# The next layer's RMSNorm moved into the output projection, by token block; conv output weights loaded ahead

## The edit

The output projection of the conv layer now goes block by block of tokens, with all eight feature tiles in each block; so does that of the last head in the retention layer. Behind each block the next layer's RMSNorm of that block is issued (behind the last layer, the final norm), with the next layer's modulation. The norm at the start of a layer stays only in layer 0. As all eight weight tiles of the conv output are needed in every block, they get a place each: four in the two WB buffers, two in a free part of AR, two in the WA buffers; six are loaded from behind the LayerNorm statistics, ahead of the gate weights in GpSimd's queue, and two after the gate matmuls.

```diff
--- before.py
+++ after.py
@@ -417,24 +417,39 @@
                     [("XT", kt, bi), rsk, ("GM", cur["l"]), "PRM"], [tk])
                 outfun(kt, tmp, tk)
 
+        def rms_to_HT_blk(bi):
+            t0, n = BLKS[bi]
+            cj = 0 if bi < 2 else 1
+
+            def outf(kt, tmp, tk):
+                act(HT[:, kt, t0:t0 + n], tmp[:, :n], AF.Identity, [tk, ("MOD", cur["l"])], [("HT", kt, bi)],
+                    bias=SHc(kt, cj), scale=1.0)
+
+            rms_block(bi, lambda kt: GMS[cur["l"]][:, kt, cj:cj + 1], outf)
+
         def rms_to_HT():
-            for bi, (t0, n) in enumerate(BLKS):
-                cj = 0 if bi < 2 else 1
-
-                def outf(kt, tmp, tk, t0=t0, n=n, cj=cj, bi=bi):
-                    act(HT[:, kt, t0:t0 + n], tmp[:, :n], AF.Identity, [tk, ("MOD", cur["l"])], [("HT", kt, bi)],
-                        bias=SHc(kt, cj), scale=1.0)
-
-                rms_block(bi, lambda kt, cj=cj: GMS[cur["l"]][:, kt, cj:cj + 1], outf)
-
-        def final_norm():
+            for bi in range(3):
+                rms_to_HT_blk(bi)
+
+        def final_norm_blk(bi):
             yv = yT_d.rearrange("(kt p) t -> p kt t", p=128)
             o_, _w = POFF["fng"]
-            for bi, (t0, n) in enumerate(BLKS):
-                def outf(kt, tmp, tk, t0=t0, n=n, bi=bi):
-                    dma("sp", yv[:, kt, t0:t0 + n], tmp[:, :n], f"y{tk[1]}", reads=[tk], is_output=True)
-
-                rms_block(bi, lambda kt: PRM[:, o_ + kt:o_ + kt + 1], outf)
+            t0, n = BLKS[bi]
+
+            def outf(kt, tmp, tk):
+                dma("sp", yv[:, kt, t0:t0 + n], tmp[:, :n], f"y{tk[1]}", reads=[tk], is_output=True)
+
+            rms_block(bi, lambda kt: PRM[:, o_ + kt:o_ + kt + 1], outf)
+
+        def next_rms(bi):
+            l = cur["l"]
+            if l + 1 < n_layers:
+                assert not [p_ for p_ in pending if p_[0] == l + 1]
+                cur["l"] = l + 1
+                rms_to_HT_blk(bi)
+                cur["l"] = l
+            else:
+                final_norm_blk(bi)
 
         def conv_layer(l, j):
             C = AR[:, 0:16 * T].rearrange("p (c t) -> p c t", c=16)
@@ -445,7 +460,8 @@
             isS = P_("isS")
             for i in range(2):
                 s.op("dve", (lambda e, i=i: e.memset(UP[i], 0.0)), writes=[("up", i)])
-            rms_to_HT()
+            if l == 0:
+                rms_to_HT()
             odw, _w = POFF["dw"]
             odwb, _w = POFF["dwb"]
             dma("pool", WA[0][:].rearrange("p w k m -> p (w k m)"), cwin_d[j, 0, :, 0:2048], "wA0",
@@ -541,6 +557,12 @@
                 act(m2[:, :n], m2[:, :n], AF.Sqrt, [m2k], [m2k])
                 s.op("dve", (lambda e, m2=m2, t0=t0, n=n: e.reciprocal(out=RS[:, t0:t0 + n], in_=m2[:, :n])), [m2k], [("RS", bi)])
                 stt(NMR[:, t0:t0 + n], mu[:, :n], -1.0, RS[:, t0:t0 + n], ALU.mult, ALU.mult, [muk, ("RS", bi)], [("NMR", bi)])
+            WT = [(WB[0][:, 0:2048], ("wB", 0)), (WB[0][:, 2048:4096], ("wB", 0)),
+                  (WB[1][:, 0:2048], ("wB", 1)), (WB[1][:, 2048:4096], ("wB", 1)),
+                  (AR[:, 31276:31276 + 2048], ("ARs", 0)), (AR[:, 31276 + 2048:31276 + 4096], ("ARs", 1)),
+                  (WA[0][:].rearrange("p w k m -> p (w k m)"), ("wA", 0)), (WA[1][:].rearrange("p w k m -> p (w k m)"), ("wA", 1))]
+            for ft in range(6):
+                dma("pool", WT[ft][0], cwout_d[j, ft], f"wt{ft}", writes=[WT[ft][1]], mdl=4096)
             olng, _w = POFF["lng"]
             olnb, _w = POFF["lnb"]
             dma("pool", WA[0][:, 0].rearrange("p k m -> p (k m)"), cwin_d[j, 0, :, 2048:3072], "wA0",
@@ -570,17 +592,20 @@
                         tt("dve", o_, a_, b_, ALU.mult, r_, w_)
             o_, a_, b_, r_, w_ = pend_mult.pop(0)
             tt("dve", o_, a_, b_, ALU.mult, r_, w_)
-            for ft in range(8):
-                sl = ft % 2
-                wv = WB[sl][:, 0:2048].rearrange("p (c m) -> p c m", c=16)
-                dma("pool", WB[sl][:, 0:2048], cwout_d[j, ft], f"wB{sl}", writes=[("wB", sl)], mdl=4096)
-                for bi, (t0, n) in enumerate(BLKS):
-                    cj = 0 if bi < 2 else 1
+            for ft in (6, 7):
+                dma("pool", WT[ft][0], cwout_d[j, ft], f"wt{ft}", writes=[WT[ft][1]], mdl=4096)
+            mod_drain(99)
+            for bi, (t0, n) in enumerate(BLKS):
+                cj = 0 if bi < 2 else 1
+                for ft in range(8):
+                    wt, wtk = WT[ft]
+                    wv = wt.rearrange("p (c m) -> p c m", c=16)
                     po, pok = psn()
                     mmg(po[:, :n], [(wv[:, c, :], C[:, c, t0:t0 + n]) for c in range(16)],
-                        [("wB", sl)] + [("C", c, bi) for c in range(16)], [pok])
+                        [wtk] + [("C", c, bi) for c in range(16)], [pok])
                     stt(XT[:, ft, t0:t0 + n], po[:, :n], GTc(ft, cj), XT[:, ft, t0:t0 + n], ALU.mult, ALU.add,
                         [pok, ("MOD", cur["l"]), ("XT", ft, bi)], [("XT", ft, bi)])
+                next_rms(bi)
 
         def ret_layer(l, j):
             R1 = AR[:, 0:4 * T].rearrange("p (r t) -> p r t", r=4)
@@ -901,8 +927,12 @@
                 stage(7)
                 stage(8)
                 wv = WOUT.rearrange("p (c n) -> p c n", c=4)
-                for ft in range(8):
-                    for bi, (t0, n) in enumerate(BLKS):
+                if h == H - 1:
+                    mod_drain(99)
+                order = [(ft, bi) for ft in range(8) for bi in range(3)] if h < H - 1 else [(ft, bi) for bi in range(3) for ft in range(8)]
+                for (ft, bi) in order:
+                    if True:
+                        t0, n = BLKS[bi]
                         cj = 0 if bi < 2 else 1
                         po, pok = psn()
                         nt = n // 128
@@ -912,6 +942,8 @@
                             [("KS", t_) for t_ in range(10)] + [("V", t_) for t_ in range(tt0, tt0 + nt)], [pok])
                         stt(XT[:, ft, t0:t0 + n], po[:, :n], GTc(ft, cj), XT[:, ft, t0:t0 + n], ALU.mult, ALU.add,
                             [pok, ("MOD", cur["l"]), ("XT", ft, bi)], [("XT", ft, bi)])
+                        if h == H - 1 and ft == 7:
+                            next_rms(bi)
 
         ADA0 = AR[:, 0:8 * 3072].rearrange("p (k n) -> p k n", k=8)
         av0 = adaw_d[0].rearrange("(kt p) n -> p kt n", p=128)
@@ -938,7 +970,6 @@
                 pass
             mod_drain(99)
             s.barrier()
-        final_norm()
 
         with nc.Block() as block:
             s.emit(block)
```

## What the kernel has to compute

```python
for i in range(DEPTH):                                    # DEPTH = 4
    j = i // N_MIXERS
    sh_s, sc_s, gt_s = adaln(c[:, None, :], ada_w[i], ada_b[i])
    hs = rms_norm(xs, norm_g[i]) * (1.0 + sc_s) + sh_s    # the same for the context tokens
    if i % N_MIXERS == 0:
        os_ = conv_mixer(hs, ...)       # (u * silu(g)) @ w_out, 2048 -> 1024
    else:
        os_, s = retention_mixer(hs, ...)   # 4 heads; (o * silu(g)) @ w_out, 2048 -> 1024
    xs = xs + gt_s * os_
y_sample = rms_norm(xs, final_norm_g)
```

## Baseline

| | |
|---|---|
| measured runs | 2439.55 and 2720.33 us |
| profiled execution, its own time | 2437.04 us |
| its span, slowest core (all cores) | 2435.5 us (2417.9 to 2435.5) |
| busy TensorE matmul | 1994.1 us, 82% |
| busy VectorE | 1674.8 us, 69% |
| busy ScalarE | 848.9 us, 35% |
| chain that ended last: TensorE, VectorE, ScalarE, DMA | 65%, 11%, 9%, 5% |

### Its profile

One profiled execution on the slowest core, in us unless ns is written; L12 is line 12 of the kernel. 1 busy time (PEld: TensorE's weight loads), 2 busy tenths in 40 slices (PEclk: granted clock), 3 DMA queues, 4 the chain that ended last, 5 costly groups with the idle time before them and its releaser, 6 DMA issues.

```text
span 2435.5 us, 35515 instructions; the slowest of 8 cores (2417.9 to 2435.5 us)
## 1 busy us (share of the span) xinstructions
PE 1994.1 (82%) x10856; PEld 993.3 (41%) x10856; DVE 1674.8 (69%) x3049; ACT 848.9 (35%) x1740; POOL 155.6 (6%) x220
## 2 busy tenths in 40 slices
PE   0499999989748787879858999998993879797975
PEld 0155555444414343434324555553451435353532
DVE  0588888776255757576757888886923676767676
ACT  0500000174155435353542000015705554535353
POOL 0001100000101000100000110000100000000000
PEclk9999999999969898989968999999996889898986
DMA  9144342025414445434312424310442142424132
GB/s 204 22 53 53 37 51 35 10 31 100 64 24 87 113 61 133 50 112 70 98 24 36 53 36 52 44 18 9 65 93 52 27 132 42 128 37 128 29 104 87
DMA packets 148823, 158.60 MB, mean 65 GB/s; under 512 B 80672, under 2 KB 87840, under 8 KB 148256
## 3 DMA queue, kind: packets, MB, share of 16 engines
q0 software_dynamic: 116064, 92.29, 27.0%
q1 hardware_dynamic: 32576, 64.05, 7.5%
HBM read 201.40 MB, written 47.19 MB: 102 GB/s over the span
## 4 chain that ended last, share of the span: by engine, by line
PE 65%; DVE 11%; ACT 9%; issue 8%; DMA 5%; another core or an unknown queue 0%; DVEq 0%; ACTq 0%; POOL 0%; SPq 0%; POOLq 0%
PE ps L317 62%; ACT AR L300 4%; DVE TF L303 2%; DMA ADA<-adaw 2%; DMA AR<-adaw 2%; ACT HT L300 2%; DVE RSB L413 2%; DVE TF L312 2%; ACT TB L300 1%; DVE AR L303 1%; PE ps L408 1%; PE ps L533 1%; DVE SMALL L814 1%; PE ps L321 1%; ACT L300 1%
## 5 line engine op out<-in xcount | busy, mean ns | idle before, releaser
L317 PE MATMUL ps<-AR 128*128 128x512 bf16 (+2 forms) x3968 | 791.5, 350 | 12.7 <-ACT AR L300 6.9
L317 PE MATMUL ps<-HT,WA 128*128 128x512 bf16 (+1 forms) x2688 | 526.0, 353 | 12.8 <-DMA WA<-cwin 6.2
L317 PEld LDWEIGHTS ps<-AR 128*128 128x128 bf16 x3968 | 384.2, 98 | 365.4 <-issue 48.4
L317 PEld LDWEIGHTS ps<-HT,WA 128*128 128x128 bf16 x2688 | 262.6, 100 | 244.8 <-issue 46.7
L312 DVE SCALAR_TENSOR_TENSOR TF<-AR,PRM,TF 128x512 f32<-128x512 bf16 (+1 forms) x480 | 317.8, 662 | 50.8 <-DVE TF L312 0.9
L317 PE MATMUL ps<-WB,HT 128*128 128x512 bf16 x1280 | 301.7, 384 | 3.5 <-DVE TB L303 1.9
L300 ACT ACTIVATE TF<-ps 128x512 f32<-128x512 f32 (+1 forms) x96 | 50.4, 526 | 631.2 <-DVE TF L312 328.5
L312 DVE SCALAR_TENSOR_TENSOR XT<-ps,MOD,XT 128x512 f32<-128x512 f32 (+1 forms) x240 | 153.0, 659 | 143.0 <-PE ps L317 136.7
L408 PE MATMUL ps<-TB,ONESD 128*128 128x512 bf16 (+1 forms) x120 | 59.7, 497 | 166.5 <-ACT TB L300 150.6
L317 PEld LDWEIGHTS ps<-WB,HT 128*128 128x128 bf16 x1280 | 122.2, 99 | 137.6 <-issue 9.6
L300 ACT ACTIVATE AR<-ps,COLS 128x256 bf16<-128x256 bf16 x240 | 113.8, 474 | 181.6 <-PE ps L317 107.3
(11 more groups left out here) (81 smaller groups left out, 1932.9 us busy)
## 6 DMA issues: line engine op xcount, KB each, us to landing
st<-FST SPq DMA_DIRECT2D x160, 256.0 KB, 2.0
ADA<-adaw POOLq DMA_DIRECT2D x72, 256.0 KB, 6.8
WA<-cwin POOLq DMA_DIRECT2D x32, 512.0 KB, 5.8
WB<-rwvg POOLq DMA_DIRECT2D x16, 1024.0 KB, 19.1
WA<-cwin POOLq DMA_DIRECT2D x32, 256.0 KB, 3.9
WB<-cwout POOLq DMA_DIRECT2D x16, 512.0 KB, 5.3
FST<-ext SPq DMA_DIRECT2D x16, 512.0 KB, 11.5
AR<-rwout POOLq DMA_DIRECT2D x8, 1024.0 KB, 12.6
```

Source lines behind the costliest of these rows:

```text
L317: s.op("pe", (lambda e, l=l, r=r, i=i: e.matmul(out, lhsT=l, rhs=r, start=(i == 0), stop=(i == n - 1))), reads, writes, signal=(i == n - 1))
```

## Forecast, written ahead of the run

The prediction took a serial chain of projection, barrier and whole RMSNorm, not TensorE's throughput, as the bound around the change. Savings of 33 + 33 + 9 + 8 = 83 us off 2437 to 2439 gave 2356 us, between 2320 and 2394.

## Measured

Faster: a run takes 1.9% less time than it did.

| | before | after |
|---|---|---|
| measured time (median) | 2439.1 us | 2390.3 us |
| ratio of the two, 95% interval | | 0.9811 [0.9798, 0.9823] |
| span of core 2 | 2435.5 us | 2384.6 us |
| spans of all cores | 2417.9 to 2435.5 us | 2373.0 to 2391.4 us |

The kernel is 1.9% faster; the time lies in the forecast range, 34 us above the likeliest value. The medians take in every execution; in the undisturbed ones alone, from which the ratios are taken, they are 2436.4 and 2390.3 us, 46.1 us apart. The page after is that of core 6, its slowest core; where the two kernels are compared instruction by instruction, both are read on core 2.

A forecast was written before the change was run, and what follows sets the result against it.

The forecast's parts named there:

- the forecast's four gains: Savings at the two conv-to-retention boundaries (33 us each), the retention-to-conv boundary (9 us net) and the final norm (8 us).
- Conv to retention: Conv projection into next layer: exposed norm falls from 54.7 to 21.5 us (3.5 stall, 18 left exposed), saving 33 us, twice.
- Retention to conv: Last head's projection into next conv layer: overlap saves 15 us, less first input weights exposed behind the barrier, 9 us net.
- The final norm: Behind the last retention layer: the same overlap of norm and projection saves about 8 us, less its output waits.
- the loads ahead gain nothing: Conv output weights: prefetch itself gains nothing, as they already arrived under some 8.6 us of matmuls per tile.
- The way to a slower kernel that it feared: Prefetches delay gate weights, later-barrier loads starve each layer's start by 25 us or more: 2450 us; chance of slower 0.03.

## Afterwards

### Why the prediction was right in its direction and 34 us short

The time lies 4 us inside the upper end of the forecast range (2320 to 2394 us), and two of the forecast's four gains turned out to be losses: that the total still fell inside is owed to the width of the range. The forecast gave 0.86 to a gain of more than 2%; the ratio, 0.9811, is a little short of that, though its interval [0.9798, 0.9823] touches it. Single times below are of core 2; a stretch runs between two instructions of VectorE that both kernels have.

**The main cause.** The gain comes from the two boundaries from a conv to a retention layer: there the RMSNorm runs on VectorE and ScalarE while TensorE goes on with the projection's matmuls, and 26.0 and 27.9 us of exposed norm are gone. With the conv layers' part of the change alone the kernel took 2386.3 us (ratio 0.9782), less than the full change's 2390.3 us (0.9811). The retention layers' part alone made it slower (ratio 1.0029), and the loads ahead alone did nothing (0.9998). The order by token block without the norm in it was not run by itself.

**Why one projection can hide a norm and the other cannot.** The busy time of each engine before the change, on core 2, in a conv projection and in that of the last head (stretch, length, then PE, PEld, DVE, ACT, POOL busy in us, granted clock, DMA share, GB/s):

```profile
588.00:655.00 67.00, 66.51 (x372) 36.15 (x370) 15.78 (x24) 0.00 (x0) 4.22 (x6) 1.00 0.36 77
...
1230.00:1250.00 20.00, 20.00 (x97) 9.88 (x95) 14.39 (x23) 2.14 (x7) 0.00 (x0) 0.87 0.00 1
```

In the conv projection VectorE is busy for 15.78 of 67 us and has room for the norm. In the last head's it is busy for 14.39 of 20: adding the results to XT takes nearly as long as the matmuls that make them, so a norm that VectorE must do lengthens this stretch by about its own time. The Trainium skill's page "PSUM — Partial Sum Buffer" (Engine vs sequencer instructions) states that the queues of ScalarE and VectorE are strict FIFO. The trace agrees for VectorE: after the change the updates of block 1 in the last head follow directly on the eight scalings of block 0, and TensorE stands idle 7.31 us meanwhile, until VectorE's update frees a PSUM bank:

```profile
1220.12 5.39 DVE L312 SCALAR_TENSOR_TENSOR TF<-XT,GM,RSB 128x512 f32<-128x512 f32 x8
1225.43 4.03 DVE L312 SCALAR_TENSOR_TENSOR XT<-ps,MOD,XT 128x512 f32<-128x512 f32 x6
...
1226.32 4.67 PE L317 MATMUL ps<-AR 128*128 128x512 bf16 x12 [7.31 <-DVE XT L312]
```

**Conv to retention, forecast 33 us each, measured 26.0 and 27.9.** The forecast counted 73.2 us from the old end of the projection (654.5 us) to the next layer's first long piece of matmuls in the chain of waits (727.7), and 40 us of that left after the change: 21.5 of norm and 18.5 of decay tables. The 40 us came out: counted from the first update of XT, VectorE's first product of the next layer now stands 39.9 us behind the place where the projection used to end (105.5 against 65.7 us). That is luck in part, since two errors cancel: the projection ends 12.0 us later, not 3.5 (the statistics matmuls of blocks 0 and 1 take 3.9 us each in it, and TensorE stands idle for 2.35), and 10.0 us of norm lie behind it, not 18. What was mis-sized is the 73.2 us. VectorE, which then works without a gap until 729 us, had begun the next layer's first product at 720.33, and TensorE had done 40 matmuls of that stage before, beneath the last block's norm:

```profile
713.88 9.24 PE L317 MATMUL ps<-HT,WA 128*128 128x512 bf16 x40
```

Only 65.8 us could be cut, so the saving was put 7.4 us too high at this boundary; the stretch from the first update of XT to that product shrank by 26.0 us, from 131.5 to 105.5.

**Retention to conv, forecast 9 us, measured a loss of 3.3.** From the last head's first update to the last write of HT the stretch fell from 66.2 to 56.3 us: the overlap gave 9.9 us, not 15. Then 13.2 us were lost behind the barrier, not 6: from the last write of HT to the first conv result it went from 17.3 to 30.5 us. With the first input weights loaded ahead of the barrier this piece was 24.5 us, so the exposed load is 6 us of the 13.2, as forecast. The other 7 us stayed with the load away. They are work that used to run beneath the norm: before, 40 input matmuls had started ahead of the last block's scaling (1294.19); now all of them start behind the barrier.

```profile
1290.91 9.15 PE L317 MATMUL ps<-HT,WA 128*128 128x512 bf16 x40
```

The chain of waits bears this out. With the load away it runs over 47 input matmuls (11.27 us) behind the last write of HT, where before 8 stood on it (1.05 us), and ScalarE's result for the third block came 12.5 us after that write in place of 5.1; from there on both kernels take about 12 us to the first conv result. VectorE's fills, which moved behind the barrier too, were done before: VectorE waited 2.46 us for ScalarE behind them. A run that moves these matmuls alone was not made.

**The final norm, forecast a gain of 8 us, measured a loss of 5.5.** The step that failed is the assumption that the final norm was as serial as the one between layers. It was not: it writes no HT, so ScalarE was free to square the next block while VectorE took the reciprocal, as these lines from before show:

```profile
2405.20 4.38 ACT L300 ACTIVATE TB<-XT 128x512 bf16<-128x512 f32 x8
2405.39 3.35 DVE L413 RECIPROCAL RSB<-RSB 128x512 f32<-128x512 f32 x1 [0.82 <-ACT RSB L300]
```

The stretch from the last head's first update of XT to the end grew from 54.8 to 60.3 us. VectorE's waits in it, first before (core 2, 2380 to 2436 us), then after (2324 to 2385 us); columns: who waited for whom, us in total, times, longest:

```profile
DVE RSB L307 <- PE ps L408: 5.2, 1, 5.2
```

```profile
DVE RSB L307 <- PE ps L408: 9.3, 3, 3.2
```

Before, only the first block waited for its statistics; after, every block does, since its squares need its updates, and its statistics stand behind its projection in TensorE's order. These waits grew by 4.1 us; shorter waits elsewhere give 1.0 of it back, so that VectorE is done 3.1 us later. The other 2.4 us lie behind VectorE's last instruction, which used to end 2.1 us before the end and now ends 4.5 us before it. There SyncE waits for TensorE's queue at the end of the program:

```profile
SPq L974 <- PEq L974: 2.6, 1, 2.6
```

Before, this wait was 0.2 us, and with the retention layers' part alone it was 0.2 us too, and the stretch 57.9 us, a loss of 3.1. So the 2.4 us are not the fused norm's by itself; what TensorE's queue does in that time was not settled. Moving each norm one block later, with four or with eight buffers for the squares, left the stretch at 58.7 and 58.8 us: neither order removes the first two blocks' waits. With all eight squares ready 5.7 us early, the wait is the statistics matmuls' own time behind the next block's projection in TensorE's order. Statistics in the midst of a projection were not tried.

**The sum.** Forecast 33 + 33 + 9 + 8 = 83 us; by the four stretches 26.0 + 27.9 - 3.3 - 5.5 = 45.1 us; by the ratio of 0.9811 some 46 us. Of the 38 us between the first two, some 12 belong to the two conv boundaries and some 26 to the two ends of retention layers, whose sign was wrong. The forecast that the loads ahead gain nothing was right. The way to a slower kernel that it feared, loads that starve the gate matmuls and each layer's start by 25 us or more, did not come about: TensorE's waits for the conv input weights were 6.2 us in all before and 16.8 after, of which 13.8 are the idle time at layer 2's start, with its 6 us of exposed load.

### What to carry to other kernels

Fusing a stage into the one before paid here only where the engine that does the new work had room: look at that engine's busy time in that very stretch (VectorE 15.78 of 67 us against 14.39 of 20), not at TensorE's. Measure what is to be cut between two instructions of the engine that bounds both kernels, since others may already run ahead in the gap (40 matmuls here). And when work moves ahead of a barrier, ask what it used to cover: here a weight load (6 us) and early matmuls (7 us) came into the open behind it.

### What the runs showed of the hardware that was not expected

Statistics matmuls of 512 columns, each with a wait on its own square and a signal of its own, follow each other 0.53 us apart, even with all squares ready and the granted clock at 1.00 (2348 to 2352 us in the kernel with the norms one block later and eight buffers for the squares). Sixteen matmuls of the same shape, also with a constant matrix, with one signal behind the last, take 3.62 us in the conv layer's LayerNorm (the changed kernel, core 2, the granted clock at 1.00 too), about 0.22 us each. First two of the former, then the latter:

```profile
2348.50 0.38 PE L411 MATMUL ps<-AR,ONESD 128*128 128x512 bf16 x1 [0.37 <-PE ps L317]
2349.03 0.38 PE L411 MATMUL ps<-AR,ONESD 128*128 128x512 bf16 x1
...
475.00 3.62 PE L543 MATMUL ps<-AR,ONESI 128*128 128x512 bf16 x16
```

So a block's eight statistics matmuls take some 4.2 us, where eight at the closer spacing would take 1.8 (both estimated from these spacings). The Trainium skill's page "TensorE: Matmul & The Clock Gate" (The cost: per-tile semaphore tail) states that increments by every tile's matmul serialize, at about 26 ns each, and that one on the last is enough. The section is on small tiles packed into the array. The direction agrees with these rows, the size does not: the difference here is some 0.3 us per matmul. Whether the signal or the wait makes it was not separated.
